# Mixture-of-experts stage: experts ordered by row count on the chip, and 64-row places run in two column halves

### Which function is being tuned?

```python
def hier_moe(h, w_rg, b_rg, w_re, b_re, w_gate, w_up, w_down):
    ...
    g_sel = jnp.argmax(pg, axis=-1)
    ...
    top_p, top_i = lax.top_k(jax.nn.softmax(le_sel, axis=-1), TOP_K)
    ...
# for every token, its TOP_K = 2 experts of N_EXPERTS = 32, weighted:
#   (silu(h @ w_gate[e]) * (h @ w_up[e])) @ w_down[e]
# h: [n, 1024], w_gate[e], w_up[e]: [1024, 512], w_down[e]: [512, 1024]
```

### What does the change do?

The router now also sorts the experts by how many rows they have, on the chip: a row and a column of keys (32 times the count plus a tie-breaker) are compared, the sum of the comparison is each expert's place, and a 32 by 32 permutation reorders the row lists and gives the list of experts, `es`, from which SyncE reads the expert number of each load. Experts 0 and 1 keep places 0 and 1. With n rows in all, an expert with over 64 rows can't stand behind place 1 + n/65, so places from `full` on (25 in layer 0, 17 in layer 1) have 64 rows at most: 7 places in layer 0, 15 in layer 1. They all stand at the end. A small place gathers 64 rows as 128 half rows, so it needs half as many transposes; its matmuls have 64 stationary columns and go in pairs, one into partitions 0 to 63 and one into 64 to 127, each with half of the weight's columns. Its gate and up thus take 16 matmuls of 256 columns each, and its down 8 of 512, in one bank instead of two. Activation, copies and store have half the elements. The loads of the weights keep their size. The normed tokens are written with their columns permuted, so that transposes read contiguous columns, and the upper halves of the 64-row places in DRAM are zeroed at the start. The diff, cut:

```diff
+
+            HALF = P // 2
+            full = 2 + 2 * n_t * P // (HALF + 1)
+            seq, big, small_ = [0, 1], list(range(2, full)), list(range(full, NEXP))
+            seq += big + small_
+
+            def is_small(e):
+                return seq[e] >= full
...
-                    mm_acc(PS[:, 5, 0:32], [(ones[:], C[:, m, :]) for m in range(n_t)]).then_inc(*r_mm.up((L, "counts")))
+                    mm_acc(PS[:, 5, 0:32], [(ones[:], C[:, m, :]) for m in range(n_t)])
+                    mm_acc(PS[0:32, 5, 32:34], [(C[:, m, :], ones[:, 0:2]) for m in range(n_t)]).then_inc(
+                        *r_mm.up((L, "counts")))
 
                     for c in range(2):
                         for n in range(n_t):
                             T.wait_ge(*step.at((L, "place", c, n)))
-                            ins = T.matmul(PS[:, 3, 0:32], place(c, n), prod[:, c, n, :], start=c + n == 0,
+                            ins = T.matmul(PS[0:32, 3, 0:P], prod[:, c, n, :], place(c, n), start=c + n == 0,
                                            stop=c == 1 and n == n_t - 1)
                     ins.then_inc(*r_mm.up((L, "tokens")))
...
+                    T.wait_ge(*step.at((L, "by_expert")))
+                    T.matmul(PS[:, 1, 0:32], idxT[:, 0, :], perm[:], start=True, stop=True).then_inc(*r_mm.up((L, "ordered")))
+                    T.wait_ge(*step.at((L, "twice")))
+                    T.matmul(PS[:, 5, 64:96], idxT[:, 1, :], perm[:], start=True, stop=True)
+                    T.matmul(PS[0:1, 5, 96:128], idf[0:32, 0:1], perm[:], start=True, stop=True)
+                    T.matmul(PS[:, 5, 128:160], place_of[:].to_broadcast([32, P]), ident[0:32, 0:32], start=True,
+                             stop=True).then_inc(*r_mm.up((L, "places")))
...
-                    V.scalar_tensor_tensor(h[:], X[:, tiles[n], :], small[:, 8 + n:9 + n], mg[who], ALU.mult,
+                    h = h.rearrange("s (t p) -> s t p", p=P)
+                    V.scalar_tensor_tensor(h, by_part(X[:, tiles[n], :]), small[:, 8 + n:9 + n], by_part(mg[who]), ALU.mult,
                                            ALU.mult).then_inc(*normed.up())
                     V.wait_ge(*normed.last())
-                    V.tensor_tensor(h[:], h[:], ms[who], ALU.add).then_inc(*normed.up((name, n)))
+                    V.tensor_tensor(h, h, by_part(ms[who]), ALU.add).then_inc(*normed.up((name, n)))
+
+
+                def by_part(row):
+                    return row.rearrange("s (p t) -> s t p", t=KT)
...
+                    V.wait_ge(*r_mm.at((L, "counts")))
+                    d(V.scalar_tensor_tensor, krow[:], PS[0:32, 5, 0:32], 32.0, kb[0:32, 0:32], ALU.mult, ALU.add)
+                    d(V.scalar_tensor_tensor, kcol[:], PS[0:32, 5, 32:33], 32.0, kb[0:32, 32:33], ALU.mult, ALU.add)
+                    d(V.tensor_scalar, krow[:], krow[:], kcol[:], None, ALU.is_gt)
+                    d(V.tensor_reduce, place_of[:], krow[:], AX, ALU.add)
+                    d(V.tensor_scalar, perm[:], io[0:32, 0:32], place_of[:], None, ALU.is_equal)
                     keyed(("second",), V.tensor_tensor, e2[:], m2[:], m1[:], ALU.subtract)
                     V.wait_ge(*r_mm.at((L, "tokens")))
-                    keyed(("idx",), V.tensor_copy, idx[:, 0:NEXP], PS[:, 3, 0:32])
+                    keyed(("by_expert",), V.tensor_copy, idxT[:, 0, :], PS[0:32, 3, 0:P])
+                    for half in range(2):
+                        V.wait_ge(*step.last())
+                        V.tensor_copy(idxT[:, 1, half * HALF:(half + 1) * HALF], PS[0:32, 3, 0:HALF]).then_inc(
+                            *step.up((L, "twice") if half else None))
+                    V.wait_ge(*r_mm.at((L, "ordered")))
+                    keyed(("idx",), V.tensor_copy, idx[:, 0:NEXP], PS[:, 1, 0:32])
+                    V.wait_ge(*r_mm.at((L, "places")))
+                    keyed(("es",), V.tensor_copy, es[:], PS[0:1, 5, 96:128])
+                    d(V.tensor_scalar, idx2f[:], PS[:, 5, 64:96], 2.0, kb[:, 33:34], ALU.mult, ALU.add)
+                    keyed(("idx2",), V.tensor_copy, idx2[:], idx2f[:])
+                    d(V.tensor_copy, pi_row[:], PS[:, 5, 128:160])
...
+
+
+                def gather_small(block, n, up):
+                    G.indirect_dma_start(xe[n][:, 0:D // 2], None, h_halves,
+                                         bass.IndirectOffsetOnAxis(ap=idx2[:, block:block + 1], axis=0)).then_inc(*up)
+
+                def x_small(t):
+                    return xT[:, t % 4, t // 4 * HALF:(t // 4 + 1) * HALF]
+
+                def a_small(j):
+                    return aT[:, j % 2 * P + j // 2 * HALF:j % 2 * P + (j // 2 + 1) * HALF]
...
+                def into_experts(e, w, bank):
+                    if not is_small(e):
+                        return mm_acc(PS[:, bank, :], [(xT[:, k, :], W[w][e % 2][:, k, :]) for k in range(KT)])
+                    for k in range(KT):
+                        for b in range(2):
+                            ins = T.matmul(PS[HALF * b:HALF * b + HALF, bank, 0:DEXP // 2], x_small(k),
+                                           W[w][e % 2][:, k, b * DEXP // 2:(b + 1) * DEXP // 2], start=k == 0, stop=k == KT - 1)
+                    return ins
...
                         if e + 1 < NEXP:
                             turn_x(e + 1)
                         if e:
                             T.wait_ge(*aT_got.at((L, e - 1)))
                             T.wait_ge(*w_in[2][1 - n].at((L, e - 1)))
                             for c in range(2):
-                                if e >= 2:
+                                if e >= 2 and not (c and is_small(e - 2)):
                                     T.wait_ge(*(y_s if c else y_v).at((L, e - 2)))
+                            if is_small(e - 1):
+                                for j in range(4):
+                                    for c in range(2):
+                                        ins = T.matmul(PS[HALF * c:HALF * c + HALF, Y[0], :], a_small(j),
+                                                       W[2][1 - n][:, j, c * 512:c * 512 + 512], start=j == 0, stop=j == 3)
+                                ins.then_inc(*down_mm.up((L, e - 1, 1)))
+                                continue
+                            for c in range(2):
...
+                        if is_small(e):
+                            G.wait_ge(*step.at((L, "idx2")))
+                            gather_small(seq[e], e % 2, x_in[e % 2].up((L, e)))
+                        else:
+                            gather(seq[e], e % 2, x_in[e % 2].up((L, e)))
...
+                def store(e):
+                    n, r = e % 2, seq[e] * P
+                    Q.wait_ge(*y_v.at((L, e)))
+                    if is_small(e):
+                        for c in range(2):
+                            Q.dma_start(y_dram[r:r + HALF, c * 512:(c + 1) * 512], y[n][HALF * c:HALF * c + HALF, 0:512]).then_inc(
+                                *y_out[n].up((L, e) if c else None))
+                    else:
+                        Q.wait_ge(*y_s.at((L, e)))
+                        Q.dma_start(y_dram[r:r + P, :], y[n]).then_inc(*y_out[n].up((L, e)))
+
                 def sync():
+                    Q.wait_ge(*step.at((L, "es")))
+                    expert = {}
                     for e in range(NEXP + 1):
                         n = e % 2
                         if e + 2 < NEXP:
+                            s = seq[e + 2]
+                            expert[e + 2] = Q.value_load(es[0:1, s:s + 1], min_val=0, max_val=NEXP - 1)
                             Q.wait_ge(*gate_mm.at((L, e)))
-                            load_w(0, e + 2, n, w_in[0][n].up((L, e + 2)))
+                            load_w(0, expert[e + 2], n, w_in[0][n].up((L, e + 2)))
                             Q.wait_ge(*up_mm.at((L, e)))
-                            load_w(1, e + 2, n, w_in[1][n].up((L, e + 2)))
+                            load_w(1, expert[e + 2], n, w_in[1][n].up((L, e + 2)))
...
                             if e + 1 < NEXP:
                                 Q.wait_ge(*down_mm.at((L, e - 1, 1)))
-                                load_w(2, e + 1, 1 - n, w_in[2][1 - n].up((L, e + 1)))
-                            Q.wait_ge(*y_v.at((L, e - 1)))
-                            Q.wait_ge(*y_s.at((L, e - 1)))
-                            Q.dma_start(y_dram[(e - 1) * P:e * P, :], y[1 - n]).then_inc(*y_out[1 - n].up((L, e - 1)))
+                                load_w(2, expert[e + 1], 1 - n, w_in[2][1 - n].up((L, e + 1)))
+                            store(e - 1)
```

More of the change, by code:

```diff
@@ L143, in shape_constants @@
     c["before"] = (q < k).astype(np.float32)
+    order = (31 - np.arange(32) + 100000 * np.maximum(2 - np.arange(32), 0)).astype(np.float32)
+    rb = np.zeros((P, 34), np.float32)
+    rb[:, 0:32], rb[0:32, 32], rb[64:, 33] = order[None, :], order, 1
+    c["route_bias"] = rb
     c["iota128"] = np.broadcast_to(np.arange(P, dtype=np.float32), (P, P)).copy()
```

(60 more changed lines are left out.)

### Where does the old version spend its time?

One profiled execution on the slowest core, in us unless ns is written; L12 is line 12 of the kernel. 1 busy time (PEld: TensorE's weight loads), 2 busy tenths in 40 slices (PEclk: granted clock), 3 DMA queues, 4 the chain that ended last, 5 costly groups with the idle time before them and its releaser, 6 DMA issues. The chain is left out here.

```text
span 3793.8 us, 36654 instructions
## 1 busy us (share of the span) xinstructions
PE 3502.5 (92%) x14996; PEld 2008.1 (53%) x14996; DVE 936.7 (25%) x1824; ACT 825.8 (22%) x1572; POOL 101.9 (3%) x108
## 2 busy tenths in 40 slices
PE   7998999997999998889999999679998899999995
PEld 5654677775455555454444444346666444444442
DVE  3311222221222544441101001144444311000002
ACT  3322111111233445320111111142333211111112
POOL 0000000000000000000000000000000000000000
PEclk9999999998999999889999999859999899999997
DMA  6131355554310000327999999421110579999983
GB/s 205 61 100 32 79 150 165 173 155 146 119 31 9 5 23 1 142 112 265 331 378 334 333 339 334 128 67 34 34 34 14 212 272 334 348 336 333 338 330 134
DMA packets 277021, 661.15 MB, mean 174 GB/s; under 512 B 34222, under 2 KB 188046, under 8 KB 260398
## 3 DMA queue, kind: packets, MB, share of 16 engines
q1 hardware_dynamic: 264110, 614.63, 46.9%
q0 software_dynamic: 12736, 44.06, 3.1%
HBM read 609.00 MB, written 46.91 MB: 173 GB/s over the span
## 5 line engine op out<-in xcount | busy, mean ns | idle before, releaser
L205 PE MATMUL PS<-W,hT 128*128 128x512 f32 x2048 | 903.4, 594 | 5.5 <-DVE hT L2713 4.1
L205 PEld LDWEIGHTS PS<-W,hT 128*128 128x128 f32 x2048 | 385.3, 191 | 467.0 <-issue 460.3
L205 PE MATMUL PS<-W,e_aT 128*128 128x512 f32 x1024 | 450.2, 592 | 1.5 <-ACT e_aT L2704 1.5
L205 PE MATMUL PS<-hT,WB 128*128 128x512 f32 (+2 forms) x864 | 362.2, 578 | 18.3 <-DMA sinT<-in_c_dil_sin 6.2
L2724 DVE TENSOR_TENSOR hT<-hT,PS 128x512 f32<-128x512 f32 x64 | 44.0, 688 | 1079.0 <-PE PS L205 1079.0
L205 PEld LDWEIGHTS PS<-W,e_aT 128*128 128x128 f32 x1024 | 189.9, 190 | 217.2 <-issue 215.2
L205 PEld LDWEIGHTS PS<-hT,WB 128*128 128x128 f32 (+1 forms) x864 | 163.1, 192 | 199.6 <-issue 167.6
L205 PE MATMUL PS<-W,OT 128*128 128x512 f32 x320 | 143.9, 610 | 17.9 <-DMA W<-in_na_w_out 9.0
L2614 POOL DMA_INDIRECT hT<-h_dram,idx x64 | 60.6, 946 | 3451.8 <-DVE idx L2482 2269.5
L205 PE MATMUL PS<-hT,ws 128*128 128x384 f32 (+1 forms) x384 | 142.0, 527 | 8.5 <-DMA ws<-in_na_w_in 8.5
L205 PEld LDWEIGHTS PS<-WB,hT 128*128 128x128 f32 x1248 | 140.8, 192 | 3.5 <-issue 2.9
(11 more groups left out here) (426 smaller groups left out, 4002.5 us busy)
## 6 DMA issues: line engine op xcount, KB each, us to landing
W<-in_moe_w_gate SPq DMA_DIRECT2D x64, 2048.0 KB, 9.5
W<-in_moe_w_up SPq DMA_DIRECT2D x64, 2048.0 KB, 8.9
W<-in_moe_w_down SPq DMA_DIRECT2D x64, 2048.0 KB, 10.2
y_dram<-hT SPq DMA_DIRECT2D x64, 512.0 KB, 10.8
WB<-in_w_in_b SPq DMA_DIRECT2D x56, 512.0 KB, 6.2
OT<-in_w_ada SPq DMA_DIRECT2D x24, 1024.0 KB, 5.4
hT<-in_w_ada SPq DMA_DIRECT2D x24, 1024.0 KB, 8.2
ws<-in_na_w_in SPq DMA_DIRECT2D x24, 512.0 KB, 5.3
```

What stands on the lines that cost most here:

```text
L205: ins = T.matmul(out_ap, a, b, start=j == 0, stop=j == n - 1)
```

### How fast was the old version?

| | |
|---|---|
| median of 3 runs | 3795.76 us (3793.86 to 3796.05) |
| the profiled execution's own time | 3795.61 us |
| its span in the profile | 3793.8 us |
| busy share: TensorE, VectorE, ScalarE | 92%, 25%, 22% |
| granted TensorE clock, mean | 0.951 |
| gate and up matmuls, two layers | 903.4 us |
| down matmuls, two layers | 450.2 us |
| first gather of the rows, layer 0 and layer 1 | at 1711.34 and 3036.28 us |
| router matmuls that sum `counts`, layer 0 and layer 1 | 2.75 and 1.90 us |
| router matmuls that build the row lists, layer 0 and layer 1 | 5.33 and 3.62 us |

### What was expected?

The prediction took TensorE to bound the expert stage, then weight loads to bind the small places; 115 us gone there less 7 us for the router gave 108 us, so 3688 us, predicted as 3690 us, range 3662 to 3722.

### Faster or slower?

New time over old: 0.957, so faster.

The changed kernel takes 3632.19 us (3629.65 to 3633.51, 4 runs) against 3795.91 us before (3793.86 to 3797.14, 4 runs): 163.7 us less, a ratio of 0.957 with a 95% interval of 0.956 to 0.958. The profiled execution took 3629.65 us; its span is 3627.7 us, 166.1 us shorter than the span before.

The account below looks back on a forecast made before the run.

Parts of the forecast that it names:

- The column halves were forecast to overlap: Expert stage, small places: a pair of column-half matmuls costs half, so a small place needs about 11.1 us of TensorE.
- The weights were forecast to bind then: Small places: 6.82 MB moved each, 6.29 MB of it weights, so loads set the pace at 18.6 us a place.
- The rate at full share would be 333/0.91 = 366 GB/s, so 18.6 us: Expert-stage DMA: 333 GB/s at share 0.91 taken as 366 GB/s at full share, so 6.82 MB take 18.6 us.
- N-2 places of each layer: Expert stage: loads run two places ahead, so only N-2 of a layer's N small places are paced by loads, 18.6 us each.
- The small places were counted as 21.93 us each before: Kernel before, gate to gate: seven places take 153 us and fifteen 329 us, against 109 and 258 us after.
- the 16 us forecast for the ends of the two layers: Each layer's small places: about 16 us for the two outstanding down loads and the last down product.
- 115 us forecast for the places: Small places of both layers: 44 us gone for the seven and 71 us for the fifteen, 115 us together.
- The router was forecast to cost 7 us more: Router, ahead of the first gather: additional small matmuls and copies, some 3.5 us in each layer, 7 us in all.
- 108 us forecast: Whole kernel: 115 us gone in the small places less 7 us for the router, so 3688 us.
- The clock was the doubt: Small places: sparser TensorE kept at half clock, 22.2 us a place, some 3808 us; slower by over 0.2% had chance 0.03.

### Why was the prediction right on the cause and wrong on the size?

The main cause of the 163.7 us is that the two column halves work at the same time. With both matmuls of a pair put into one half, and everything else as small as in the changed kernel, the kernel took 3797.97 us, as before the change; with them in two halves it takes 3632.19 us.

- **The column halves were forecast to overlap, and a small place (an expert with at most 64 rows) to cost TensorE 11.1 us.** Right: it is 11.6 us, against 21.9 us for a full place. Most of the half microsecond between lies where TensorE changes between full-width transposes and column-half pairs (0.15 to 0.17 us each time). The start times of column-half matmuls in the attention of the same kernel (pairs 0.03 us apart, the next pair 0.21 us on) were enough to know it. The Trainium skill says the same (TensorEngine Tiling (Array Packing), Key Properties): tiles run their loads and matmuls in parallel. The trace agrees: 3.6 us for a group that takes 7.1 us in one half.
- **The weights were forecast to bind then.** Right: in the later small places of each layer gate, and mostly up, wait for the DMA of their weights, and with three quarters of the down weights left out in the small places the kernel took 3573.33 us, 58.9 us less than with all of them.
- **"The rate at full share would be 333/0.91 = 366 GB/s, so 18.6 us" a place.** This is the step that failed. The load-bound places took 16.2 us each at 421 GB/s (6.82 MB / 421 GB/s = 16.2 us). Dividing by the busy share takes it as proportional to throughput. It is not: a share of 0.91 went with 333 GB/s, 1.00 with 394 (the halves one after the other) and 1.02 with 421. The kernel before with half of its matmuls left out, which moves the same bytes, went from 333 to 422 GB/s while the share rose from 0.91 to 1.01. Over the N-2 places of each layer that the prediction priced by loads, 18 in all, the error is 18 x 2.4 = 43 us. (The 18 count loads, not waits: TensorE runs the first small places of a layer at its own 11.6 us on weights that are already there, and falls back to the pace of the loads behind them.) The Trainium skill (DMA: Bandwidth & Descriptors, Where 436 GB/s comes from) sets the limit of loads from HBM at about 358 GB/s a core, which is a stack's rate divided by two cores, and that of the fabric at 435; it also counts a measured 425 GB/s as near the fabric's rate. Here, with one core in use, the DMA engines moved 421 GB/s, over nine tenths of it weight loads, which agrees with the 425 and decides against 358 as the limit of a core that runs alone.
- **The small places were counted as 21.93 us each before.** This left out the end of a layer: before, the last place's down product ends 29.5 us behind the start of its gate, so each layer had some 8 us more to lose, 15 us in all. The other way, the N = 7 and 15 small places took 3.9 and 4.7 us longer than 16 us + (N - 2) x 16.2 us, so the 16 us forecast for the ends of the two layers were 9 us too few in all. 43 + 15 - 9 gives 49 us of the 50 us between 115 us forecast for the places and 165.4 us measured.
- **The router was forecast to cost 7 us more.** Too much, by some 5 us: with the sorting alone the kernel took 3797.23 us against 3795.41 us, a ratio of 1.0008 (0.9999 to 1.0018), and in the trace of the changed kernel the router is 1.1 us longer. The sort runs beside the row-list matmuls. In layer 0 these became shorter (4.06 us in place of 5.33), which nearly pays for the 0.9 us of permutation behind them and a start 0.6 us later; in layer 1 they did not, and 0.9 us stay. With the 50 us above, these 5 make 55 of the 56 us between 108 us forecast and 163.7 us measured.
- **The clock was the doubt: a TensorE with gaps might be held at half clock, and a small place take 22.2 us.** It had no weight: in the load-bound places TensorE is busy 122 of 156 us and the granted clock is 0.95. Five groups took 5.2 to 5.4 us in place of 3.67, at a mean granted clock of 0.68 or 0.69, between the levels of 1.2 and 2.4 GHz. Each followed a wait of 2.1 to 2.6 us for weights, but other groups behind such waits ran at the full clock. The periods from gate to gate that hold a slow gate group are 15.9 to 16.4 us, much as the others there, since a place waits for its weights anyway.

The first gather of layer 0 comes 4.4 us earlier after the change, from drifts of one or two microseconds at a time in earlier stages that the change doesn't touch; with the halves one after the other, in a kernel that is the same as the changed one up to there, it came 2.0 us later than before, and with the sorting alone 5.9 us earlier. So it is no part of the change, and its cause stays open.

### What carries over to other kernels?

When an expert has at most 64 rows, two matmuls with 64 stationary columns in alternating column halves double TensorE's rate in fp32; smaller rows without the second half brought nothing here. Once TensorE falls under the loads, the new pace is bytes over the highest rate that the kernel sustains with loads queued, and that rate is not the present one divided by the busy share: measure it, for instance with half of the matmuls left out. What is gained beyond is bounded by the weights: a load-bound small place takes 16.2 us, of which TensorE needs 11.6, and TensorE was idle for 34 of the 156 us of that stretch.

### What did the runs show of the hardware?

- DMA share and throughput don't move together. In this stage a share of 0.91 went with 333 GB/s, 1.00 with 394 (the column halves one after the other), 0.99 with 403 and 1.02 with 421, each a mean over 54 to 156 us. At a share of 0.91 the engines could still move a quarter more, and at 1.00 still 7% more.
- The column halves overlap beyond neighbours in the instruction stream, and across groups: with all of one half issued before the other a place took 17.0 us, between 11.6 us for strict alternation and 21.92 us for one half alone. The last down matmuls of one place ran beside the first gate matmuls of the next.
- Going from full-width transposes to column-half matmuls and back costs little: a group of 16 pairs takes 3.61 us from start to start, where 16 x 0.215 us are 3.44 us, and four transposes between column-half groups take 0.59 us from start to start, where they take 0.44 us between full-width groups.
